# Loading an expert's w_down as two row blocks with 8 KB lines instead of two column blocks with 4 KB lines

**Profile.** One profiled execution on the slowest core, in us unless ns is written; L12 is line 12 of the kernel. 1 busy time (PEld: TensorE's weight loads), 2 busy tenths in 40 slices (PEclk: granted clock), 3 DMA queues, 4 the chain that ended last, 5 costly groups with the idle time before them and its releaser, 6 DMA issues.

```text
span 1743.1 us, 23428 instructions
## 1 busy us (share of the span) xinstructions
PE 1394.9 (80%) x8519; PEld 790.5 (45%) x8520; DVE 913.2 (52%) x1782; ACT 560.0 (32%) x788; POOL 43.2 (2%) x62
## 2 busy tenths in 40 slices
PE   6897699999988999967777777776778777767774
PEld 5676587777777888822222222222222222222221
DVE  3694588538755665354534444353535443535344
ACT  5443245356644333322212222222222222222122
POOL 5000000000000001000000000000000000000000
PEclk9897899999999999989989999899999998998898
DMA  8452266465536465669999999999969999999995
GB/s 235 121 150 75 61 197 180 155 189 157 155 113 238 170 241 188 256 272 416 419 417 419 417 418 418 417 419 416 419 249 418 418 418 417 419 416 419 416 419 235
DMA packets 143325, 522.61 MB, mean 300 GB/s; under 512 B 20256, under 2 KB 24672, under 8 KB 110128
## 3 DMA queue, kind: packets, MB, share of 16 engines
q1 hardware_dynamic: 141200, 519.11, 77.8%
q0 software_dynamic: 1264, 1.83, 0.4%
q10 hardware_dynamic: 816, 1.06, 0.2%
HBM read 515.41 MB, written 2.10 MB: 297 GB/s over the span
## 4 chain that ended last, share of the span: by engine, by line
PE 46%; DMA 40%; DVE 5%; ACT 5%; issue 2%; SPq 1%; POOL 0%; DVEq 0%; ACTq 0%
DMA r<-in_expert_w_up 36%; PE pb L1516 18%; PE pb L1663 11%; PE pb L1812 7%; DMA ring<-in_expert_w_up 3%; PE pb L1846 2%; SPq L453 1%; PE pb L1779 1%; PE pb L1860 1%; PE pb L1560 1%; PE pb L1551 1%; DVE ring_r L855 1%; PE pb L1861 1%; ACT ring_r L497 1%; ACT L748 1%
## 5 line engine op out<-in xcount | busy, mean ns | idle before, releaser
L1516 PE MATMUL pb<-ring_r,ht_r 128*128 128x512 f32 x1024 | 336.8, 411 | 48.1 <-DVE ring_r L855 46.8
L1516 PEld LDWEIGHTS pb<-ring_r,ht_r 128*128 128x128 f32 x1024 | 197.2, 198 | 94.9 <-DVE ring_r L855 44.8
L497 ACT ACTIVATE ring_r<-ring 128x1024 fp32r<-128x1024 f32 x128 | 134.6, 1058 | 223.3 <-PE pb L1516 202.7
L855 DVE TENSOR_TENSOR ring_r<-ring,ring_r 128x1024 fp32r<-128x1024 f32 x128 | 155.0, 1223 | 42.0 <-ACT ring_r L497 38.7
L1424 DVE TENSOR_TENSOR xa<-xa,pb 128x512 f32<-128x512 f32 x264 | 169.1, 681 | 9.6 <-PE pb L1861 9.5
L1860 PE MATMUL pb<-z_r,ht_r 128*128 128x512 f32 x264 | 125.0, 473 | 43.5 <-PE pb L1846 21.6
L752 ACT ACTIVATE z_r<-pb 128x512 fp32r<-128x512 f32 x132 | 78.9, 597 | 245.8 <-PE pb L1846 245.8
L1417 DVE TENSOR_TENSOR ypk_r<-pb,z_r 128x512 fp32r<-128x512 f32 x132 | 91.3, 692 | 125.1 <-ACT z_r L752 125.1
L1812 PE MATMUL pb<-r,ht 128*32 128x512 f32 x528 | 86.4, 786 | 75.0 <-DMA r<-in_expert_w_up 75.0
L1812 PE MATMUL pb<-ring,ht 128*32 128x512 f32 x1056 | 126.6, 596 | 10.5 <-DMA ring<-in_expert_w_up 10.5
L1860 PEld LDWEIGHTS pb<-z_r,ht_r 128*128 128x128 f32 x264 | 51.8, 196 | 176.8 <-DVE xa L1424 109.8
(11 more groups left out here) (346 smaller groups left out, 1836.7 us busy)
## 6 DMA issues: line engine op xcount, KB each, us to landing
ring<-in_w_in SPq DMA_DIRECT2D x128, 512.0 KB, 3.7
s<-in_expert_w_gate SPq DMA_DIRECT2D x32, 2048.0 KB, 21.6
ring<-in_expert_w_gate SPq DMA_DIRECT2D x32, 2048.0 KB, 23.3
ring<-in_expert_w_up SPq DMA_DIRECT2D x32, 2048.0 KB, 25.9
r<-in_expert_w_up SPq DMA_DIRECT2D x32, 2048.0 KB, 26.8
r<-in_expert_w_down SPq DMA_DIRECT2D x32, 2048.0 KB, 23.1
ring<-in_expert_w_down SPq DMA_DIRECT2D x32, 2048.0 KB, 22.8
ring<-in_w_out SPq DMA_DIRECT2D x8, 2048.0 KB, 8.0
```

The lines of the kernel that those rows point to most:

```text
L497: act.activation(ring_r[:, hi_piece(p)], ring[:, raw_piece(p)], ACT.Copy).then_inc(S["whi_ok"], 1)
L855: v.tensor_tensor(ring_r[:, raw_piece(p)], ring[:, raw_piece(p)], ring_r[:, hi_piece(p)].bitcast(F32), ALU.subtract).then_inc(S["wlo_ok"], 1)
L1516: ins = pe.matmul(pb[b0 + t][:], x_, w_[:, kk, :], start=(kt == 0 and j == 0), stop=(kt == KT - 1 and j == 2))
```

**Timings so far.**

- measured time: 1748.36 us (1747.21 to 1748.65)
- the profiled execution's own time: 1744.86 us
- its span: 1743.1 us
- PE / DVE / ACT busy: 80% / 52% / 32% of the span
- chain that ended last: PE 46%, DMA 40%; the r<-in_expert_w_up load alone 36%
- DMA: 522.61 MB; slices 19 to 40 of 40 at 416 to 419 GB/s but for slice 30 (249) and the last (235)
- loads of each chunk kind: 32, of 2048 KB
- line 1779, 16 matmuls in a gather: 544, so 34 gathers: one ahead of the loop and one in each of 33 items

**Reference program.**

```python
D_MODEL, N_EXPERTS, D_FF_EXPERT, TOP_K = 2048, 32, 512, 2      # 256 tokens, float32

def expert_block(args):
    tok, e = args
    xb = hf[tok]
    a = jax.nn.silu(xb @ w_gate[e]) * (xb @ w_up[e])           # 2048 x 512 each
    return a @ w_down[e]                                       # 512 x 2048

ys = lax.map(expert_block, (buf_tok.reshape(n_blocks, MOE_BLOCK), block_e))
out = jnp.zeros((n_tok, dm), hf.dtype).at[buf_tok].add(ys * buf_w[:, None])
```

**Modification.** Both w_down chunks now hold two of the four row blocks of 128 rows, with whole rows of 2048 numbers (8 KB), where they held one half of the columns of all four row blocks (lines of 4 KB). Every column block of the product reads both chunks, so `down(0)` waits for both, and both slots are given back after `down(3)`. Bytes, matmuls and their order are the same.

```diff
                 w = a["expert_w_down"][0, e].rearrange("e (k p) n -> p (e k) n", k=FK)
                 for c in range(2):
-                    yield w[:, :, c * W:(c + 1) * W], "d"
+                    yield w[:, 2 * c:2 * c + 2, :], "k"
...
-                dst = slot(s_).rearrange("p (k n) -> p k n", k=2 if kind == "k" else FK)
+                dst = slot(s_).rearrange("p (k n) -> p k n", k=2)
...
                 def down(n):
-                    if n % 2 == 0:
-                        s_ = EXP_SLOT[4 + n // 2]
-                        pe.wait_ge(full[s_], loads * 16 + 16 * FILLS[s_])
+                    if n == 0:
+                        for s_ in (EXP_SLOT[4], EXP_SLOT[5]):
+                            pe.wait_ge(full[s_], loads * 16 + 16 * FILLS[s_])
                     if n >= 2:
                         pe.wait_ge(S["dn_lo"], i * 4 + n - 1)
-                    wv = slot(EXP_SLOT[4 + n // 2]).rearrange("p (k n) -> p k n", k=FK)
                     for k in range(FK):
+                        wv = slot(EXP_SLOT[4 + k // 2])[:, (k % 2) * D:(k % 2 + 1) * D]
                         ins = pe.matmul(pb[5 + n % 2][32 * k:32 * k + 32, :], aTe[:, k, :],
-                                        wv[:, k, (n % 2) * BLK:(n % 2 + 1) * BLK], start=True, stop=True)
+                                        wv[:, n * BLK:(n + 1) * BLK], start=True, stop=True)
                     ins.then_inc(S["dn_ps"], 1)
-                    if n % 2:
+                    if n == 3:
                         pe.wait_ge(S["dn_ps"], i * 4 + n + 1)
-                        pe.sem_inc(S["item_chunk"], 1)
+                        pe.sem_inc(S["item_chunk"], 2)
```

**Forecast.** Expert weight loads were taken to set the time over the second half of the span. 10.1 us gained, less 3.8 us for later starts and 1 us for later slots, gave -5.3 us: 1743 us, range 1738 to 1748.

**Outcome.** New time over old: 0.9971, so close to no change.

The changed kernel takes 1743.06 us (median of 9, 1738.12 to 1744.66) where the one before took 1747.93 us beside it (1744.66 to 1749.8): a ratio of 0.9971, 95% interval 0.9960 to 0.9982, so 3.1 to 7.0 us faster. The profiled execution took 1743.83 us, its span is 1742.1 us.

The account below looks back on a forecast made before the run.

Parts of the forecast that it names:

- The rate falls in the slices of w_down because of its lines, and will be that of gate and up: Loads, second half: 408 GB/s in seven slices of twenty where w_down passes, 422 in the others; 8 KB lines remove this.
- 0.35 us less for each expert: Expert weight loads: the 4.19 MB of w_down should go from 10.28 to 9.93 us.
- the packets under 8 KB at nearly half: Load view before the change: nearly half of the packets were said to be under 8 KB.
- 29 times that, 10.1 us in all: Of 32 experts' loads, one under the dense stage and two ending where TensorE goes on are left out; 10.1 us gained.
- The down product starts 1.9 us later, and a usual item absorbs it: First column block waits for both w_down chunks, 1.9 us later; the wait for the next up chunk takes that in.
- 1.9 us at the end: Last item: the later start of the down product stays as a cost of 1.9 us.
- 1.9 us at the expert with two items: Item that repeats an expert without a load: loads stand still, so the later start costs 1.9 us.
- 1 us in all for slots given back late where the queue is empty: First and repeated item: first slot given back some 4.7 us later, estimated to cost 1 us in all.
- 4.8 us: Forecast cost of the later start and the later slots together: 3.8 us plus 1 us.
- The net: Whole kernel: -10.1 + 3.8 + 1 = -5.3 us, giving 1743 us.

**Why the prediction was right, and where it was off.**

The forecast was 1743 us, in 1738 to 1748, most likely faster by over 0.2%; the kernel took 1743.06 us beside 1747.93 us (ratio 0.9960 to 0.9982).

The main cause of the outcome: the w_down loads are cut into pieces of 8 KB instead of 4 KB, and in the second half of the span the loads set the pace. From one up product to the next an item (one expert with up to 32 of its tokens) fell from 421.76 / 14 = 30.13 us to 417.46 / 14 = 29.82 us, while the mean rate of the loads rose from 418 to 422 GB/s. With the new waits (the first column block waits for both w_down chunks, and both slots are given back after the fourth) kept and only the 8 KB rows landing as two 4 KB pieces each, the item was back at 30.11 us and the kernel took 1751.89 us, 8.8 us more. With the new waits on the old 4 KB lines the item was 30.12 us and the kernel took 1751.67 us. With gate and up put into 4 KB lines and w_down kept at 8 KB the item was 30.42 us, 0.60 us above the changed kernel's: twice the 0.30 us for twice the bytes.

- The rate falls in the slices of w_down because of its lines, and will be that of gate and up: right. The low slices vanished, and came back with the 4 KB pieces alone.
- 0.35 us less for each expert: mis-sized. It was 0.304 us (30.126 - 29.822). The term rested on the means of seven and thirteen slices of 1.5 us, the length of one item, and such slices scatter from 399 to 437 GB/s. Taken at the changed kernel's rate for gate and up, the item of before leaves about 409 GB/s for w_down instead of 408 (an estimate from the two item lengths); item lengths would have been the better source. The prediction also put the packets under 8 KB at nearly half, where the load view has 2,215 of 4,263, just over half; no term hangs on it.
- 29 times that, 10.1 us in all: the sum came out at (1752.80 - 775.79) - (1742.10 - 775.42) = 10.3 us between the kernel with the new waits on old lines and the changed one. But 25 x 0.30 = 7.5 us of it come from the steady items and 0.9 us from the three at the start. Of the 1.8 us round the repeated expert about 0.9 us are three further loads; the remaining 0.9 us go with a granted clock of 0.92 against 0.95 in that stretch, and their cause was not tested. So the 10.1 us came out partly by luck: too much for each expert, and a part that is no gain of the loads.
- The down product starts 1.9 us later, and a usual item absorbs it: right. It started 10.03 us instead of 8.02 us after the up product; TensorE's wait for the next up chunk had been 2.21 to 3.06 us (the prediction says 3.06 us in every item) and was 0.75 to 1.95 us. Over fourteen steady items the new waits alone moved the time by -0.14 us.
- 1.9 us at the end: it was 1.85 us in the changed kernel and 1.99 us with the new waits alone.
- 1.9 us at the expert with two items, because the loads stand still there, and 1 us in all for slots given back late where the queue is empty: the size came close, the working did not. With the new waits alone the stretch round the repeated expert (the one whose second item brings no load) grew by 2.0 us and the first items by 0.2 us. But at the item after which the loads stand still, the down product came only 0.85 us later (10.22 instead of 9.37 us after the up product, as the kernel before ran that up product at a low granted clock, in 3.25 us instead of 1.92 us), and the first load after the pause 0.28 us later. In the changed kernel these were 0.63 and 0.76 us. Most of the 2.0 us lies in the two items behind the pause, which TensorE paces: 52.67 us at a granted clock of 0.90, where the kernel before took 50.86 us at 0.97. How a slower TensorE delays the landing that ends the stretch is not shown, so the cause of the 2.0 us stays open in part. The changed kernel, at 1.00, took 49.56 us for these two items, and its stretch grew by 0.2 us in all, 1.1 us if the 0.9 us of three faster loads are added back. The whole cost of the waits in the expert part, with the new waits alone, was 977.01 - 973.01 = 4.0 us, not 4.8 us.
- The net: 10.3 us gained less 4.0 us paid is 6.3 us in the expert part, where 5.3 us was forecast; the 0.9 us that go with the clock stand in both and cancel. The medians differ by 4.9 us, and the medians of the kernel with new waits alone and of the one before differ by 3.6 us, which fits 4.0 us. Where the 1.4 us between 6.3 and 4.9 us went is open. The dense part took 770.09 us in the profile before and 775.42 us in the one after, with a granted clock of 0.98 and 0.95 in one stretch of it, though none of its lines was changed. That difference is as large as the effect, and a comparison of the two whole spans (1743.1 and 1742.1 us) would have hidden it.

The Trainium skill, "Perfetto Trace Analysis", section "DMA Optimizations", advises larger transfers where a kernel is bound by its loads and names a step from 2 KB to 4 KB or 8 KB. The traces here agree in direction, but the step from 4 KB to 8 KB took 0.30 us, some 3%, from the 10 us of an expert's w_down loads, and 1% from the item.

**What to carry to other kernels.**

Where the loads run without a gap, compare the rate slice by slice inside one period of the loop: here the chunks whose lines were shorter than their neighbours' showed as a lower stretch, and what such a stretch can give back is its excess time times the number of periods that the loads really pace. Then price the coarser waits that longer lines bring at the places where no load stands behind the product, the last item and any item without a load, since here they cost nothing in the 25 steady items, where the wait for the next chunk took them in. Only the last item's cost (1.9 to 2.0 us) came as reckoned; round an item without a load, look at what TensorE's clock does as well. An effect of 0.3% is best read from stage lengths in the timeline, as the span around them can scatter by as much.

**What the runs showed of the hardware.**

The load views from 900 to 1250 us, before and then after:

```profile
DMA packets 25097, 146.16 MB, mean 418 GB/s; under 512 B 1117, under 2 KB 1117, under 8 KB 13394
```

```profile
DMA packets 19146, 147.67 MB, mean 422 GB/s; under 512 B 1120, under 2 KB 1120, under 8 KB 1120
```

- Each extra packet cost about 10 ns of its engine. An expert's w_down is 512 packets of 8 KB or 1,024 of 4 KB (two experts in 60 us: some 2,000 packets under 8 KB vanished). Spread evenly that is 32 more on each of the core's 16 DMA engines, and 0.304 us / 32 = 9.5 ns, an estimate. The two load views agree: 5,951 more packets went with 1.51 MB less in the same time, which at 422 GB/s is 3.6 us for 372 packets of an engine, 9.6 ns each. The Trainium skill, "DMA: Bandwidth & Descriptors", section "Why small descriptors are slow (HBM only)", names about three cycles for each packet as one of two fixed costs. With the 850 MHz of the section "Where 436 GB/s comes from" that is an estimate of 3.5 ns for this cost, 0.11 us for an expert; the 0.30 us measured here are nearly three times that, and the measurement decides.
- The order of matmuls over the column groups set TensorE's time here, where the tiles are 32 columns wide. Going round four groups, 16 matmuls took 1.92 us, about 0.43 us for every four. Alternating between two groups, as the kernel with gate and up in 4 KB lines did, pairs started about 0.43 us apart and 16 matmuls took 3.6 us, at a granted clock of 1.00 in both stretches. The Trainium skill, "TensorEngine Tiling (Array Packing)", section "Key Properties", says that different tiles can load weights and multiply in parallel, and these times agree.
